# Where and in what pieces the first operands of the merge are split into high and low parts

## The diff under test

The two weight tiles are loaded six steps before step 100 (the sixth head begins there) instead of in the last head, and are split at steps 100 to 105 in three pieces each of 4 x 128 columns. The first two y tiles are split at steps 146 to 153 in four pieces each of 512 columns. ScalarE casts every piece, VectorE subtracts it one step later. The third y tile is still handled whole, its cast stands at step 160, ahead of the last output copies. GpSimd's two passes over the second weight tile are gone.

```diff
+    W_EARLY, Y_EARLY = 100, STEPS - 14
+    def early_piece(q):
+        return (W_EARLY + q, "w", q // 3, q % 3) if q < 6 else (Y_EARLY + q - 6, "y", (q - 6) // 4, (q - 6) % 4)
...
-            pool.wait_ge(ahead["w_loaded"][1], 16)
-            pool.wait_ge(ahead["w_split_hi"], 1)
-            pool.wait_ge(ahead["w_split"], 1)
-            pool.tensor_tensor(ahead["w_hi"][1][:, :, :], ahead["raw"][1][:, :, :],
-                               ones_col[:, 0:1, None].broadcast_to([P, N_BR * BR_K, P]), ALU.mult).then_inc(ahead["w_split_hi"], 1)
-            pool.wait_ge(ahead["w_split_hi"], 2)
-            pool.tensor_tensor(ahead["w_lo"][1][:, :, :], ahead["raw"][1][:, :, :], ahead["w_hi"][1][:, :, :],
-                               ALU.subtract).then_inc(ahead["w_split"], 1)
...
+                if t == W_EARLY - 6:
                     w_view = w_branch.rearrange("o b (k p) n -> p (o b k) n", p=P)
                     for b in range(2):
                         sp.dma_start(ahead["raw"][b][:, :, :], w_view[:, :, b * P:(b + 1) * P]).then_inc(ahead["w_loaded"][b], 16)
...
-            def early_high(c, b):
-                act.wait_ge(ahead["y_loaded"][c, b], 16)
-                nc.scalar.copy(ahead["y_hi"][c, b][:, :], ahead["y_lo"][c, b][:, :].bitcast(F32)).then_inc(ahead["y_high"], 1)
+            def high_piece(kind, index, piece):
+                if kind == "w":
+                    k = slice(piece * BR_K, (piece + 1) * BR_K)
+                    act.wait_ge(ahead["w_loaded"][index], 16)
+                    m = nc.scalar.copy(ahead["w_hi"][index][:, k, :], ahead["raw"][index][:, k, :])
+                else:
+                    cols, tile = slice(piece * CH, (piece + 1) * CH), (0, ORDER[index])
+                    act.wait_ge(ahead["y_loaded"][tile], 16)
+                    m = nc.scalar.copy(ahead["y_hi"][tile][:, cols], ahead["y_lo"][tile][:, cols].bitcast(F32))
+                m.then_inc(ahead["early_high"], 1)
...
-                if t == STEPS - 13:
-                    act.wait_ge(ahead["w_loaded"][0], 16)
-                    nc.scalar.copy(ahead["w_hi"][0][:, :, :], ahead["raw"][0][:, :, :]).then_inc(ahead["w_split_hi"], 1)
-                if t == STEPS - 10:
-                    early_high(0, 1)
-                if t == STEPS - 7:
-                    early_high(0, 2)
+                for q in range(14):
+                    if t == early_piece(q)[0]:
+                        high_piece(*early_piece(q)[1:])
+                if t == STEPS:
+                    act.wait_ge(ahead["y_loaded"][0, 0], 16)
+                    nc.scalar.copy(ahead["y_hi"][0, 0][:, :], ahead["y_lo"][0, 0][:, :].bitcast(F32)).then_inc(ahead["early_high"], 1)
                 for n in range(CHUNKS):
                     if t == last_step(n) + 3:
                         copy_out(n)
-            early_high(0, 0)
...
+            def low_piece(q, kind, index, piece):
+                dve.wait_ge(ahead["early_high"], q + 1)
+                if kind == "w":
+                    k = slice(piece * BR_K, (piece + 1) * BR_K)
+                    m = dve.tensor_tensor(ahead["w_lo"][index][:, k, :], ahead["raw"][index][:, k, :], ahead["w_hi"][index][:, k, :], ALU.subtract)
+                    if piece == N_BR - 1:
+                        m.then_inc(ahead["w_split"], 1)
+                else:
+                    cols, tile = slice(piece * CH, (piece + 1) * CH), (0, ORDER[index])
+                    m = dve.tensor_tensor(ahead["y_lo"][tile][:, cols], ahead["y_lo"][tile][:, cols].bitcast(F32), ahead["y_hi"][tile][:, cols],
+                                          ALU.subtract)
+                    if piece == BR_K - 1:
+                        m.then_inc(ahead["y_low"], 1)
...
-                if t == STEPS - 11:
-                    dve.wait_ge(ahead["w_split_hi"], 1)
-                    dve.tensor_tensor(ahead["w_lo"][0][:, :, :], ahead["raw"][0][:, :, :], ahead["w_hi"][0][:, :, :],
-                                      ALU.subtract).then_inc(ahead["w_split"], 1)
-                for j, s in enumerate((STEPS - 8, STEPS - 5, STEPS + 4)):
-                    if t == s:
-                        dve.wait_ge(ahead["y_high"], j + 1)
-                        dve.tensor_tensor(ahead["y_lo"][0, ORDER[j]][:, :], ahead["y_lo"][0, ORDER[j]][:, :].bitcast(F32),
-                                          ahead["y_hi"][0, ORDER[j]][:, :], ALU.subtract).then_inc(ahead["y_low"], 1)
+                for q in range(14):
+                    if t == early_piece(q)[0] + 1:
+                        low_piece(q, *early_piece(q)[1:])
+                if t == STEPS + 4:
+                    dve.wait_ge(ahead["early_high"], 15)
+                    dve.tensor_tensor(ahead["y_lo"][0, 0][:, :], ahead["y_lo"][0, 0][:, :].bitcast(F32), ahead["y_hi"][0, 0][:, :],
+                                      ALU.subtract).then_inc(ahead["y_low"], 1)
```

More of the change, by code:

```diff
@@ L1401, in merge_ahead @@
              "y_loaded": {(c, b): sem(f"y_early{c}{b}") for c, b in ((0, 1), (0, 2), (0, 0), (1, 1))},
-             "w_split_hi": sem("w_split_hi"), "w_split": sem("w_split"), "y_high": sem("y_high"), "y_low": sem("y_low"),
+             "early_high": sem("early_high"), "w_split_hi": sem("w_split_hi"), "w_split": sem("w_split"), "y_high": sem("y_high"), "y_low": sem("y_low"),
              "product": sem("product")}
@@ L1543, in split @@
                 pool.tensor_tensor(w_hi[b][:, :, :], raw[b][:, :, :], ones_col[:, 0:1, None].broadcast_to(list(raw[b].shape)), ALU.mult).then_inc(w_split_hi, 1)
-                pool.wait_ge(w_split_hi, t + 1)
+                pool.wait_ge(w_split_hi, t - 1)
                 pool.tensor_tensor(w_lo[b][:, :, :], raw[b][:, :, :], w_hi[b][:, :, :], ALU.subtract).then_inc(w_split, 1)
@@ L1608, in low @@
             def low(c, b):
-                dve.wait_ge(y_high, branch(c, b) + 1)
+                dve.wait_ge(y_high, branch(c, b) + 1 - N_BR)
                 dve.tensor_tensor(part_of(y_lo, c, b), part_of(y_lo, c, b).bitcast(F32), part_of(y_hi, c, b), ALU.subtract).then_inc(y_low, 1)
```

## The program it belongs to

```python
def forgetting_attention(q, k, v, log_f):
    S = q.shape[2]
    c = jnp.cumsum(log_f, axis=-1)
    ...
        s = jnp.einsum('bhqd,bhkd->bhqk', qb, kb).astype(jnp.float32) * scale
        s = s + c[:, :, q0:q1, None] - c[:, :, None, :q1]
        ...
        p = jax.nn.softmax(s, axis=-1)
        outs.append(jnp.einsum('bhqk,bhkd->bhqd', p.astype(vb.dtype), vb))
...
def hybrid_mixer(h, w_in, b_fgate, b_gate, g_q, g_k, w_pool, s_pool, g_sgu, w_sgu, b_sgu, w_branch, w_out):
    ...
    y_a = forgetting_attention(q, k, v, log_f).transpose(0, 2, 1, 3).reshape(B, S, A_WIDTH)
    y_b = multiscale_pool(z[..., OFF_P:OFF_U], w_pool, s_pool)
    y_c = spatial_gating(jax.nn.gelu(z[..., OFF_U:OFF_G]), g_sgu, w_sgu, b_sgu)
    gates = jax.nn.sigmoid(z[..., OFF_G:].reshape(B, S, N_BRANCH, D_MODEL) + b_gate)
    merged = (gates[:, :, 0] * (y_a @ w_branch[0])
              + gates[:, :, 1] * (y_b @ w_branch[1])
              + gates[:, :, 2] * (y_c @ w_branch[2]))
    return merged @ w_out
```

## The kernel as it stood

| what | value |
|---|---|
| time before, median of 3 runs | 2728.5 us (2725.6 to 2728.96) |
| profiled execution | 2735.67 us, its span 2733.8 us |
| TensorE matmuls busy | 2554.9 us (93% of the span) |
| VectorE busy | 1473.0 us (54%) |
| ScalarE busy | 1034.9 us (38%) |
| GpSimd busy | 964.5 us (35%) |
| GpSimd's low part of the probabilities, 160 times | 353.1 us, 2220 ns each in the mean |

### Its profile

The page is one execution under the profiler, slowest core; times in us unless marked ns, Lnnn a source line. Parts: engine busy times, 40 slices in busy tenths (PEclk is TensorE's granted clock), DMA queues, the critical chain, the costliest instruction groups (busy, mean ns, idle before and its releaser), DMA issues. The chain is left out here.

```text
span 2733.8 us, 37343 instructions
## 1 busy us (share of the span) xinstructions
PE 2554.9 (93%) x11986; PEld 2067.9 (76%) x11986; DVE 1473.0 (54%) x1862; ACT 1034.9 (38%) x1405; POOL 964.5 (35%) x562
## 2 busy tenths in 40 slices
PE   7999999999999999979999988999899869999995
PEld 5888877888888888857777765888688647877774
DVE  6379955443000000047777775775444388888884
ACT  6234322212111111126666663000221137888884
POOL 2212221221111112138777874434133133444443
PEclk9999999999999999979999999999999879999998
DMA  6233322111222222143333335776544269888873
GB/s 193 70 100 114 111 81 70 32 49 58 73 72 70 73 69 74 61 105 95 103 88 96 103 106 165 202 215 181 178 164 154 106 258 339 306 270 276 289 270 79
DMA packets 240176, 377.27 MB, mean 138 GB/s; under 512 B 23488, under 2 KB 140224, under 8 KB 231904
## 3 DMA queue, kind: packets, MB, share of 16 engines
q1 hardware_dynamic: 223168, 331.13, 37.2%
q0 software_dynamic: 13536, 41.96, 6.0%
q10 hardware_dynamic: 3392, 3.15, 0.6%
HBM read 315.15 MB, written 112.39 MB: 156 GB/s over the span
## 5 line engine op out<-in xcount | busy, mean ns | idle before, releaser
L363 PE MATMUL p_main<-hT_hi,p_w_hi 128*128 128x512 f32 x1504 | 596.7, 397 | 0.0
L363 PE MATMUL p_main<-hT_hi,p_w_lo 128*128 128x512 f32 x1504 | 586.8, 390 | 0.0
L363 PE MATMUL p_main<-hT_lo,p_w_hi 128*128 128x512 f32 x1504 | 586.4, 390 | 0.0
L98 POOL TENSOR_TENSOR p_w_hi<-p_w_raw,ones_col 128x1024 fp32r<-128x1024 f32 x49 | 94.8, 1935 | 899.1 <-PE p_main L363 704.9
L1044 POOL TENSOR_TENSOR at_p_lo<-at_probs,at_p_hi 128x1024 fp32r<-128x1024 f32 (+1 forms) x160 | 353.1, 2220 | 102.9 <-ACT at_probs L1262 95.9
L363 PEld LDWEIGHTS p_main<-hT_hi,p_w_hi 128*128 128x128 f32 x1504 | 283.1, 188 | 61.5 <-issue 4.1
L363 PEld LDWEIGHTS p_main<-hT_lo,p_w_hi 128*128 128x128 f32 x1504 | 283.1, 188 | 61.2 <-issue 4.1
L363 PEld LDWEIGHTS p_main<-hT_hi,p_w_lo 128*128 128x128 f32 x1504 | 282.8, 188 | 59.4
L918 DVE COPY p_gate_bias_now<-p_gate_bias 128x1 f32 (+1 forms) x24 | 3.6, 153 | 470.4 <-ACT p_arena L688 470.4
L1323 DVE TENSOR_REDUCE at_least<-me_ps 128x1 f32<-128x512 f32 (+2 forms) x320 | 180.8, 603 | 110.7 <-PE me_ps L1150 91.7
L688 ACT ACTIVATE p_arena<-p_main,p_gate_bias_now 128x512 f32<-128x512 f32 x96 | 66.2, 689 | 450.0 <-PE p_main L363 450.0
(11 more groups left out here) (345 smaller groups left out, 5063.7 us busy)
## 6 DMA issues: line engine op xcount, KB each, us to landing
ex_raw_in<-in_w_dram SPq DMA_DIRECT2D x92, 1024.0 KB
ex_raw_out<-in_w_dram SPq DMA_DIRECT2D x46, 1024.0 KB
p_w_raw<-in_w_in_dram SPq DMA_DIRECT2D x49, 512.0 KB, 4.4
branch_gates<-p_arena SPq DMA_DIRECT2D x96, 256.0 KB, 2.1
me_gate<-branch_gates SPq DMA_DIRECT2D x32, 768.0 KB, 7.4
me_y_lo<-branch_out SPq DMA_DIRECT2D x12, 1024.0 KB, 10.7
me_w_raw<-in_w_branch_dram SPq DMA_DIRECT2D x16, 768.0 KB, 9.9
p_arena<-in_x_dram SPq DMA_DIRECT2D x16, 512.0 KB, 3.8
```

The lines of the kernel that those rows point to most:

```text
L363: m = nc.tensor.matmul(main[c][:, :], w[b][:, k, :], h[:, k, cols], start=(n == 0), stop=(n == 3 * KD - 1))
```

## Forecast, written ahead of the run

At the end of attention TensorE stops being the only limit, waiting for GpSimd and merge operands. Savings of 2.5, about 1.5 and 2 to 3 us, less about 1 us, were summed to roughly 6 us: 2722 us, range 2715 to 2729.

## Timing with the edit

Change in run time: -0.29%.

| | before | changed |
|---|---|---|
| median of 15 runs each | 2728.96 us | 2722.91 us |
| range of the runs | 2725.6 to 2736.54 us | 2713.63 to 2729.19 us |
| ratio, with its 95% interval | | 0.9971 (0.996 to 0.9982) |
| span of the profiled execution | 2733.8 us | 2724.0 us |

The kernel is 0.29% faster, about 7.9 us by the ratio and 6.05 us by the medians. The two spans differ by 9.8 us.

What follows compares the result with a forecast made beforehand.

Steps and rivals of the forecast that it cites:

- The sum: Over the end of attention and the sixth head: savings less losses make roughly 6 us, giving 2722 us.
- ScalarE's wait of 1.8 us for the weights: In the tail of attention: with the weight load two heads earlier, ScalarE no longer waits 1.8 us for it.
- The weight load: Moved two heads earlier: in the tail ScalarE neither waits 1.8 us for it nor casts 1536 columns.
- Casts and subtractions of 512 columns: At the end of attention: they hold up exponentials and GpSimd less than whole tiles do, 2 to 3 us saved.
- GpSimd's two passes: Before the third early product: passes gone and last y tile cast earlier, so its operand is ready, 2.5 us saved.
- Slow matmuls: After the third early product's stall: matmuls take 0.63 not 0.39 us; about 1.5 us saved if they go with it.
- The sixth head: Six pieces there: each VectorE subtraction may wait for GpSimd and hold up a sweep, about 1 us lost in all.
- That the sum stays saved once the block ends earlier: At the end of attention: the merge's loads start with the block's end, so the roughly 6 us stay saved.

## Looking back

### Why the prediction came out at the right time, and which of its steps missed

The forecast was 2722 us, from 2728.5; the kernel took 2722.91, a ratio of 0.9971 (0.996 to 0.9982). The total was right by luck: one large term was missing from the sum, and others that were too large made up for it.

The main cause of the gain is that 1.5 MB of weights are no longer loaded in the last head. With only these loads moved two heads earlier, the old kernel became about 3.8 us faster (0.9986, interval 0.9973 to 0.9998); with the same bytes loaded again at the old place and used by nobody, the changed kernel went back to 2728.35 us (0.9995 of the kernel before, interval 0.9985 to 1.0004). The second cause, worth 2.7 us where it acts, is that VectorE's last subtraction no longer runs into a GpSimd pass.

Below, the lead of a kernel at a point is by how much earlier it gets there than the kernel before, counted from the start of the sixth head (step 100 of 160), in one execution of each.

- The sum: the terms that the prediction prices, 2.5, 1.5 and 2 to 3 us saved and 1 us lost, give 5 to 6 us. ScalarE's wait of 1.8 us for the weights is named, but would bring them to 6.8 to 7.8 us; the 6 us that were forecast have no room for it.
- The weight load: the prediction saw only ScalarE's own wait and cast. That saving came: 1.9 us of lead from the wait alone, 2.8 us with the cast gone too. But the larger part went another way, and this is the step that missed, by its path and its size. The weights stood ahead of a small load of row sums in the sync queue. That load left at 1616.87 us and not at 1607.45, and its data came at 1621.1 us and not at 1616.8. VectorE waited 5.6 us for it in program order, TensorE 3.7 us for VectorE, and then TensorE ran for a time at a granted clock of 0.50. With the loads moved alone the lead grew by 4.0 us between steps 148 and 151 of attention, where this happens. Loading the bytes again brought the waits back (5.7 and 3.8 us) and took 5.2 us of lead by step 151, without any wait of ScalarE for the weights.
- Casts and subtractions of 512 columns, put at 2 to 3 us: the mechanism is there, as TensorE waited 6.9 us for GpSimd's low parts with the y tiles whole and 3.2 us with them in pieces, and 2.2 us of lead came of it at step 159. But only 0.9 us was left at the merge, and the time with whole tiles was the same (2722.38 us). The term was too large.
- GpSimd's two passes, put at 2.5 us together with the early cast: TensorE's stall of 2.55 us ahead of the third of the four merge products that it makes early did go, and the lead grew by 2.7 us there (5.84 to 8.54). But leaving GpSimd its passes lost nothing that the times show (2722.65 us), and leaving the cast late lost nothing either (2718.57 us). Either move alone suffices; the prediction named both and could not tell that one was spare.
- Slow matmuls, put at 1.5 us and tied to that stall: the third and fourth product took 7.33 us from first start to last end before and 5.60 after, 1.7 us saved. Matmuls of 0.63 us there ran at the lower of the two levels (1.2 GHz), those of 0.39 us at 2.4 GHz; the granted clock of 1668.3 to 1671.6 us was 0.50. In the old kernel with the loads moved alone the same stall of 2.5 us stood ahead of them and they took 5.69 us at a granted clock of 1.00. The size was right, but the stall alone did not bring the low clock; what decides it stays open.
- The sixth head, put at a loss of 1 us: it lost 1.8 us, and with half the pieces as much.
- That the sum stays saved once the block ends earlier: over the changed kernel and the six variants of it and of the kernel before, the lead at the merge's first product (1.8 to 10.0 us) and the gain in time by the ratio (1.4 to 12.6 us) differ by at most 2.6 us, so it holds within that. For the changed kernel they are 9.07 and 7.9 us. The spans of single executions are a poor guide: with the bytes loaded again the span was 7.4 us under that of before.

The two moves that matter, early weight loads and the early cast, put alone into the old kernel gave 2722.64 us and a ratio of 0.9971 (0.9955 to 0.9987): all that the change gives, as far as the times can tell. By the lead at the merge (8.07 against 9.07 us), the pieces, GpSimd's relief and the sixth head's splits sum up to 1 us.

### What to carry to other kernels

Where small transfers on a critical round trip share a queue with large prefetches, read the queue's own issue and landing times: a prefetch can cost by holding back the transfer behind it, far from the engine that reads the prefetched tile. Move the prefetch to a stretch where the queue has room before restructuring the arithmetic. And undo each part of a compound change by itself: here either of two parts cured the same stall, and the most elaborate one, the pieces, was worth less than the times can show.

### What the runs showed of the hardware that was not expected

The issue of a transfer is not of fixed length. The two weight loads took 7.83 us to issue behind 3 MB of y loads; issued in the fifth head of the changed kernel, where no y tiles stood ahead of them, they took 1.42 us, and the next load, of 256 KB, 3.17 us behind them:

```profile
1470.55 1.42 SPq L1117 DMA_DIRECT2D me_w_raw<-in_w_branch_dram  x2
1472.02 3.17 SPq L1090 DMA_DIRECT2D at_v_one<-v_parts  x1
```

Spreading issues over engines saves, by the Trainium skill's page "DMA: Bandwidth & Descriptors", section "Issuing engines are not separate DMA queues", only the time of initiating a DMA, "usually small relative to the DMA itself". Here it was not small: 7.83 us of issue, where the loads landed 13.0 and 14.8 us after the start of their own. Whether issuing from another engine would have spared VectorE's wait was not tried; that the sums landed 9.3 us after an early issue in the changed kernel shows that the bytes ahead count, and not only the issue.

A subtraction of 512 columns on VectorE took 0.68 us or 2.78 us in the sixth head of the changed kernel, by whether GpSimd had started first:

```profile
1491.25 0.68 DVE L1327 TENSOR_TENSOR me_w_lo<-me_w_raw,me_w_hi 128x512 fp32r<-128x512 f32 x1
...
1494.81 2.40 POOL L1051 TENSOR_TENSOR at_p_lo<-at_probs,at_p_hi 128x1024 fp32r<-128x1024 f32 x1 [0.61 <-issue]
1494.97 2.78 DVE L1327 TENSOR_TENSOR me_w_lo<-me_w_raw,me_w_hi 128x512 fp32r<-128x512 f32 x1
...
1499.01 0.98 PE L1150 MATMUL me_ps<-at_k_a,at_q_a 66*128 66x512 f32 x2 [0.60 <-DVE at_least L1342]
```

The long one ends 0.54 us after GpSimd's pass (1497.75 against 1497.21), about its own time alone. The Trainium skill's page "SBUF — State Buffer", section "Who interferes with whom", says that a VectorE instruction with two inputs in SBUF contends with a GpSimd instruction that reads SBUF, that the ports which they share are an exclusive lock, and that the order of issue decides who is blocked. The trace agrees in both orders: GpSimd's subtraction of 1536 columns took 3.49 us when it came first and 5.43 us when VectorE did. The short piece paid this wait as the long subtraction did (2.1 us here; 3.3 us of the 5.50 us that the subtraction of 2048 columns took before the change), which is how pieces can cost as much as they save.

The early cast has a price in the changed kernel. It waits 3.1 us there for its y tile to land and starts at 1651.73 us, and the last output copy stands behind it and starts at 1653.54 us; the last output is then stored later, and TensorE waits 1.67 us at the seam to the merge. With the cast put back behind the copy that wait is 0.71 us, and the merge leads by 10.01 us and not 9.07. In the old kernel with both moves the tile had landed in time: the cast ran from 1649.25 us, ended before the copy's input was ready, and cost nothing there.
